# The low part of the next block's q formed ahead of the low parts of the turned probabilities

## The diff under test

In VectorE's program `stack_q_lo(2)` moves ahead of the two `probs_lo` of block 1, and `stack_q_lo(3)` ahead of those of block 2. No instruction is added or removed.

```diff
             stats_v(3)
             layer_norm()
+            stack_q_lo(2)
             probs_lo(1, 0)
             probs_lo(1, 1)
-            stack_q_lo(2)
             split(ZB, 0)
             split(ZB, 1)
             gain_v(0)
...
             split(ZB, 3)
+            stack_q_lo(3)
             probs_lo(2, 0)
             probs_lo(2, 1)
-            stack_q_lo(3)
             leave_zb(0)
             soft_max(3)
```

## The program it belongs to

```python
logits = einsum('bnqkgd,bnskd->bnkgqs', qb, kb) * HEAD_DIM ** -0.5
logits = where(mask, logits + bias, -1e30)
m = maximum(max(logits, -1), sink)
e = exp(logits - m)
probs = e / (sum(e, -1) + exp(sink - m))
out = einsum('bnkgqs,bnskd->bnqkgd', probs, vb)
y_b = out * silu(b_z)
```

## The kernel as it stood

| | |
|---|---|
| median of 3 runs | 214.46 us (214.18 to 216.3) |
| profiled execution | 214.46 us |
| its span, slowest core | 212.7 us (210.3 to 212.7 over the cores) |
| TensorE busy | 201.0 us, 95% |
| VectorE busy | 143.2 us, 67% |
| ScalarE busy | 115.7 us, 54% |
| GpSimd busy | 59.1 us, 28% |
| granted TensorE clock, by core | 0.982 to 0.996 |

### Profiler output for the unedited kernel

One profiled execution on the slowest core, in us unless ns is written; L12 is line 12 of the kernel. 1 busy time (PEld: TensorE's weight loads), 2 busy tenths in 40 slices (PEclk: granted clock), 3 DMA queues, 4 the chain that ended last, 5 costly groups with the idle time before them and its releaser, 6 DMA issues.

```text
span 212.7 us, 2733 instructions; the slowest of 8 cores (210.3 to 212.7 us)
## 1 busy us (share of the span) xinstructions
PE 201.0 (95%) x1006; PEld 167.1 (79%) x1006; DVE 143.2 (67%) x245; ACT 115.7 (54%) x215; POOL 59.1 (28%) x61
## 2 busy tenths in 40 slices
PE   8699999999999979999999999999999999999980
PEld 6488888888886858876878788878888888888870
DVE  1579543956699997899977997849750937261423
ACT  3265567447979539892894761658423751311120
POOL 1020001050200790199609814839100000000003
PEclk9799999999999999999999999999999999999997
DMA  6999999969400660000480302893019402323202
GB/s 109 273 319 265 342 310 322 290 171 225 165 0 3 159 235 0 0 3 0 108 279 7 102 2 55 207 206 130 0 40 208 147 3 99 99 99 99 102 0 99
DMA packets 12781, 28.08 MB, mean 132 GB/s; under 512 B 1424, under 2 KB 1872, under 8 KB 12768
## 3 DMA queue, kind: packets, MB, share of 16 engines
q1 hardware_dynamic: 11760, 25.27, 40.4%
q0 software_dynamic: 720, 2.17, 4.2%
q10 hardware_dynamic: 288, 0.46, 0.7%
HBM read 25.28 MB, written 2.62 MB: 131 GB/s over the span
## 4 chain that ended last, share of the span: by engine, by line
PE 63%; DMA 13%; DVE 12%; ACT 5%; POOL 4%; issue 1%; POOLq 0%; SPq 0%; DVEq 0%
PE wide L415 21%; PE proj_a L415 13%; PE proj_b L415 12%; PE wide L454 5%; DMA bias_scratch<-bias_rows 5%; DMA bias<-bias_scratch 5%; DMA wq_raw<-in_w_in 3%; PE pv L457 3%; PE pv L553 2%; DVE ring L907 2%; PE wide L457 2%; PE proj_a L454 2%; POOL probs_t L350 2%; DVE v_act L1049 1%; ACT probs L716 1%; PE wide L409 1%
## 5 line engine op out<-in xcount | busy, mean ns | idle before, releaser
L415 PE MATMUL wide<-ring,yt 128*128 128x512 f32 (+1 forms) x216 | 44.6, 366 | 0.0
L415 PEld LDWEIGHTS wide<-ring,yt 128*128 128x128 f32 x216 | 37.3, 189 | 6.5
L907 DVE TENSOR_TENSOR ring<-ring_raw,ring 128x1024 fp32r<-128x1024 f32 x24 | 30.7, 1302 | 7.4 <-ACT ring L638 7.2
L415 PE MATMUL proj_b<-ring,xt 128*128 128x512 f32 x144 | 35.4, 393 | 0.0
L415 PE MATMUL proj_a<-ring,xt 128*128 128x512 f32 x144 | 35.3, 393 | 0.0
L415 PEld LDWEIGHTS proj_a<-ring,xt 128*128 128x128 f32 x144 | 26.5, 188 | 5.6 <-ACT v_act L684 0.4
L415 PEld LDWEIGHTS proj_b<-ring,xt 128*128 128x128 f32 x144 | 26.6, 188 | 5.4
L638 ACT ACTIVATE ring<-ring_raw 128x1024 fp32r<-128x1024 f32 x24 | 24.8, 1055 | 10.9 <-DMA ring_raw<-in_w_out 7.5
L345 POOL TENSOR_SCALAR_AFFINE_SELECT probs_t<-probs_t 128x512 fp32r<-128x512 f32 x16 | 13.3, 831 | 37.3 <-ACT probs_t L638 37.3
L454 PE MATMUL wide<-xt,wq 128*128 128x512 f32 x72 | 21.6, 408 | 0.8 <-DVE wq L893 0.8
L761 ACT ACTIVATE squares_out<-wide 128x512 f32<-128x512 f32 (+1 forms) x9 | 4.9, 548 | 27.5 <-PE wide L415 27.5
(11 more groups left out here) (142 smaller groups left out, 326.3 us busy)
## 6 DMA issues: line engine op xcount, KB each, us to landing
ring_raw<-in_w_in SPq DMA_DIRECT2D x16, 512.0 KB, 7.0
ring_raw<-in_w_out SPq DMA_DIRECT2D x8, 512.0 KB, 6.1
xs<-in_x_rows SPq DMA_DIRECT2D x6, 512.0 KB, 5.6
wq_raw<-in_w_in SPq DMA_DIRECT2D x7, 384.0 KB, 9.9
xt_raw<-in_x_turned SPq DMA_DIRECT2D x7, 320.0 KB, 10.1
out<-xs SPq DMA_DIRECT2D x7, 256.0 KB, 2.2
zb_t<-in_x_rows SPq DMA_DIRECT2D x2, 512.0 KB, 17.3
u_act<-in_x_rows SPq DMA_DIRECT2D x1, 512.0 KB, 18.8
```

The source lines that it names most:

```text
L415: ins = pe.matmul(target, stationary(part), moving(w), start=(first and part == 0 and w == 0), stop=(last and part == 1))
L907: dve.tensor_tensor(ring_part(ring, g, i, 1), ring_part(ring_raw, g, i, 1), ring_part(ring, g, i, 0).bitcast(F32), ALU.subtract).then_inc( ...
```

## A guess before measuring

The prediction took TensorE to bound the kernel from 108 us to the end. A further TensorE wait of 1.6 to 2.0 us at the second block's attention gave 214.46 + 1.8 = 216.3 us, range 215.2 to 217.3.

## On the chip

New time over old: 1.0105, so slower.

The changed kernel took 217.26 us (median of 13 runs), the kernel before 214.43 us (13 runs). The ratio is 1.0105, 95% interval 1.0081 to 1.0129, so it is 2.3 us slower (0.0105 x 214.43); the two medians differ by 2.8 us.

What follows compares the result with a forecast made beforehand.

Steps and rivals of the forecast that it cites:

- GpSimd's late start: Second block's masks: the first of seven starts 1.6 us later, the last ends at about 100.2 to 100.6, not 98.55.
- The prediction's rival: Second block's masks: GpSimd's quicker masks end by 98.6 us, 0.3 us of score wait kept: 214.2 us; no separate chance given.
- The third block's scores: At the third block's q: swapping keeps VectorE's sum, scores start at most 0.3 us earlier, only lengthening the attention wait.
- Arrives at the end undiminished: From 108 us to the end: no TensorE wait listed, so any delay before then reaches the end in full.
- The fourth block's q: At the fourth block: q fits mostly into VectorE's 1.32 us gap, but TensorE waits for neither scores nor attention: gains nothing.

## Review

### Why the prediction was right in its direction and its time, and wrong in its sum

**The main cause.** The change puts q (1.4 us of VectorE) ahead of the first low part of the second block's probabilities, for which GpSimd's second mask waits. That mask started 1.53 us later, the last one ended 1.60 us later, and TensorE waited 2.7 instead of 0.5 us at the second block's attention: it came there 0.57 us sooner and went on 1.62 us later. Part of that was given back further on, so that TensorE is delayed by 0.9 us net. Behind the wait the granted clock fell to 1.2 GHz on five of eight cores of the profiled execution, which costs another 1.6 us each, and the time is that of the slowest core. With TensorE kept busy through the wait by ten unused matmuls, no clock fell and the kernel took 1.0046 of the time before (interval 1.0013 to 1.008) instead of 1.0105 (1.0081 to 1.0129). With only the third block's q moved, two runs took 1.012 and 1.013 of the time before, too few for an interval; with only the fourth's, the ratio was 0.9991 (0.996 to 1.0021).

**GpSimd's late start.** Forecast: the second mask 1.6 us later, the last 1.65 to 2.05 later. Measured 1.53 and 1.60. The seven masks took 8.08 us from start to end instead of 8.01: four instead of three ran beside splits and gains in 1.6 us, but none ran beside q, where two had taken 1.1 us, and the last two ran in 0.63 us each, as the prediction had it. The prediction's rival, in which GpSimd makes up its late start, did not come.

**The third block's scores.** The prediction let them start at most 0.3 us earlier, because swapping q and the low parts keeps their sum. It did not: with GpSimd idle beside it q took 1.39 us instead of 2.11, and the three together 2.71 instead of 3.54. The scores started 0.48 us earlier. That gained nothing, as the prediction said of its 0.3 us: it only lengthened the wait at the attention.

**"Arrives at the end undiminished": the step that failed.** The prediction took the list of waits, which names none of TensorE behind 108 us, to mean that a delay arrives undiminished. But TensorE did lose time there: 0.27 us for VectorE's normalised probabilities in front of the third block's turning and 0.34 us in front of the fourth block's scores, most of it for q. Both show only in the rows of the weight loads (0.54 and 0.49 us idle), and the first also in the chain of waits, which ran through VectorE up to that turning. The first came back because TensorE came later. The second came back mostly because the fourth block's q was moved too: with only the third block's q moved, 0.13 us of it came back on the two cores whose clock stayed up, and they were 1.25 us late at the last attention. So with the whole change, of 1.62 us at the attention, 0.27, 0.34 and 0.07 further on were given back, and 0.94 arrived, where the prediction had 1.6 to 2.0.

**The fourth block's q.** The prediction said that it gives nothing, since TensorE waits neither for the scores nor for the attention there. That was wrong too. With this move alone the stretch from the third block's turning to the fourth block's scores fell from 6.72 to 6.45 us on every core: it wins 0.27 us in the trace, too little for the time to show (ratio 0.9991, interval 0.996 to 1.0021), and 0.3 us of what the whole change gives back is its part (1.25 against 0.94 us).

**The clock: missing from the sum.** The prediction had no term for it. Core 7's granted clock was 0.50, that is 1.2 GHz, from 101 to 103 us after 2.7 us without a matmul, and core 1's, after a wait as long, stayed at 1.00. The Trainium skill, TensorE: Matmul & The Clock Gate, section "What's actually happening", says that the lower clock is the default and that activity releases it; the runs agree, since ten matmuls in the same wait kept all eight cores at 1.00.

The forecast of 216.3 us, 1.8 us over the time before, thus came near the measured loss (2.3 us by the ratio, 2.8 by the medians) by luck, because two errors offset each other: the delay was put at 1.8 instead of 0.9 us, and the fallen clock, 1.6 us on most cores, was left out.

**What was learnt beyond it.** With q between the two low parts, the second mask started as early as before, and still TensorE waited 2.15 us and the kernel took 1.0064 (1.0036 to 1.0092). With the change and VectorE's soft_max ahead of its splits and gains, the second mask started as late, all masks took 0.64 us, the wait vanished, and a new one of 3.6 us for VectorE made the kernel 1.022 (1.0139 to 1.0301). So the end of the masks is set by their start together with VectorE's company: one takes 0.63 us beside a VectorE operation with an operand in PSUM, 1.1 us beside q and 1.6 us beside splits and gains. The Trainium skill, SBUF — State Buffer, section "Who interferes with whom", says that a VectorE instruction with two SBUF inputs contends with a GpSimd instruction that reads SBUF, and that one with at most one such input, outside VectorE's two-port modes, does not; these durations agree.

It stays open why the clock falls on one core and not on another after equal waits.

### What to carry to other kernels

Where one engine's output is awaited by two others, reorder only after asking which of them has the longer way to TensorE: here q released the scores 0.5 us sooner and held back a chain of seven masks. Before calling TensorE free of waits, read its weight loads' idle time and the chain too, since waits of 0.3 us were missing from its own list here and gave back part of a delay. And price a new idle time of TensorE with the clock: a wait of 2.7 us cost 0.9 us net by itself and 1.6 us more on each core whose clock fell, and behind one of 2.15 us the clock fell on three of eight cores.

### What the runs showed of the hardware that was not expected

- The clock fell on none of eight cores behind a wait of 0.5 us, on three behind 2.15 us, on five (six with only the third block's q moved) behind 2.7 us, on five behind 3.6 us, and on none where ten matmuls filled 2.45 us of a wait of 2.7 us. A fall mostly cost 1.6 us, at the extremes 1.4 and 2.8 us.
- q itself took 1.39 us with GpSimd idle, 1.73 and 2.11 us with masks beside it: the slowing is mutual.
- A VectorE operation on 4 elements for each partition took 2.29 instead of 0.15 us beside GpSimd's addition over 1024 elements, until that ended; in the changed kernel one on 8 elements took 2.24 to 2.30 us instead of 0.17, on every core. A tiny operation on the chain of the soft_max can thus cost as much as a large one.
